# A hybrid decoder layer on eight cores: norm rows transposed by transfers instead of TensorE, and a score mask added by VectorE

## The edit

The rows of f2 (all tiles), mx (tiles 1 to 7) and f1 (tiles 2 to 7) are transposed by `dma_start_transpose` on ScalarE's queue, straight from `xn` into `xnT`; VectorE then multiplies `xnT` in place by the norm vector, after the post-norm steps of its point instead of before them. Some of those points move later (f2 of tiles 0 to 6; mx parts 2 and 3 of tiles 2 to 7). ScalarE waits for the earlier use of the `xnT` buffer before it issues. In tiles 2 to 6 the sliding-window scores start without the mask product, and VectorE adds the mask in the score banks ahead of the row maxima.

```diff
@@ -203,6 +203,7 @@
     rstd_done = sig("rstd_done")
     xn_done = sig("xn_done")
     tr_mm = sig("tr_mm")
+    tr_in = [sig("tr_in%d" % i) for i in range(2)]
     xnT_done = sig("xnT_done")
     gate_mm = sig("gate_mm")
     up_mm = sig("up_mm")
@@ -290,7 +291,7 @@
     for ti in range(NTILES):
         after = ("MEM", 0, 0, 0) if ti == 0 else ("MP", 0, 0, 0) if ti == 1 else ("MO", 0, ti - 1, 0)
         for s in range(3):
-            norm(("F", 0, ti, 25 + 2 * s), ("F", 0, ti, 26 + 2 * s), ("F", 0, ti, 27 + 2 * s) if s < 2 else after, "mx", ti, s)
+            norm(("F", 0, ti, 25 + 2 * s), ("F", 0, ti, 26 + 2 * s), ("F", 0, ti, 27 + 2 * s) if s < 2 else after if ti < 2 else ("MO", 0, ti - 1, 1), "mx", ti, s)
         for fi in range(2):
             for s in range(4):
                 AT["F", fi, ti, 24 + 2 * s].append(("post", "f1" if fi == 0 else "f2", ti, s))
@@ -302,14 +303,14 @@
         elif ti == 1:
             norm(("MP", 0, 0, 1), ("MP", 0, 0, 2), ("MP", 0, 0, 4), "mx", 1, 3)
         else:
-            norm(("MO", 0, ti - 1, 1), ("MO", 0, ti - 1, 2), ("MO", 0, ti - 1, 3), "mx", ti, 3)
+            norm(("MO", 0, ti - 1, 1), ("MO", 0, ti - 1, 2), ("MO", 0, ti - 1, 4), "mx", ti, 3)
         for s in range(4):
             AT["MO", 0, ti, s + 1].append(("post", "mx", ti, s))
         if ti < NTILES - 1:
             mp = [("MP", 0, ti + 1, g) for g in range(16)]
-            norm(("MO", 0, ti, 3), ("MO", 0, ti, 4), mp[2], "f2", ti, 0)
-            norm(("MO", 0, ti, 4), mp[0], mp[4], "f2", ti, 1)
-            norm(mp[0], mp[1], mp[7], "f2", ti, 2)
+            norm(("MO", 0, ti, 3), ("MO", 0, ti, 4), mp[5], "f2", ti, 0)
+            norm(("MO", 0, ti, 4), mp[0], mp[6], "f2", ti, 1)
+            norm(mp[0], mp[1], mp[8], "f2", ti, 2)
             norm(mp[2], mp[3], mp[10], "f2", ti, 3)
         else:
             for s in range(4):
@@ -356,6 +357,19 @@
             XBUF["f1", ti + 2] = b
             b = 1 - b
 
+    def by_dma(kind, ti, s):
+
+        return ti != S and (kind == "f2" or (kind == "mx" and ti > 0) or (kind == "f1" and ti > 1))
+
+    def xnT_before(kind, ti):
+
+        uses = list(XBUF)
+        n = uses.index((kind, ti))
+        k, t = [u for u in uses[:n] if XBUF[u] == XBUF[kind, ti]][-1]
+        if k == "mem":
+            return proj_mm, ("mem", 3)
+        return (proj_mm, (("g", 1), t)) if k == "mx" else (up_mm, (0 if k == "f1" else 1, t, NFC - 1))
+
 
     SEQ = []
 
@@ -516,6 +530,10 @@
         kind, s, j = unit(u)
         return slice(2 * j, 2 * j + 2) if kind == "swa" else slice(4, 6)
 
+    def masked_later(ti, u):
+
+        return 1 < ti < NTILES - 1 and unit(u)[0] == "swa"
+
     def first_block(ti, u):
         return unit(u)[0] == "swa" and ti == 0 and unit(u)[1] == 0
 
@@ -565,6 +583,8 @@
             key = (kind, ti, s)
             pn = rows(ti)
             no = pre_no(key)
+            if by_dma(*key):
+                return
             banks.claim(pe, "psb", (xnT_done, key))
             xn_done.wait_ge(pe, key)
             for kc in range(8):
@@ -587,13 +607,13 @@
                 k0 = s * 128 + (128 if first_block(ti, u) else 0)
 
                 m0 = 128 if first_block(ti, u) else 0
-                for kv in range(2):
+                for kv in range(0 if masked_later(ti, u) else 2):
                     pe.matmul(ps[:, sb_ + kv, 0:512 - m0], lhsT=ident[:], rhs=mask[:].rearrange("p a b c -> p (a b c)")[:, m0:512], start=True, stop=False)
                 for cl in range(2):
                     for kv in range(2):
                         pr = slice(kv * 64, (kv + 1) * 64)
                         m = pe.matmul(ps[:, sb_ + kv, cl * 256:cl * 256 + s * 128 + 256 - k0], lhsT=mixT[pr, 2 * j + cl, tc], rhs=kT[pr, k0:s * 128 + 256],
-                                      start=False, stop=cl == 1)
+                                      start=masked_later(ti, u), stop=cl == 1 or masked_later(ti, u))
             else:
                 if u == 2:
                     for c in range(2):
@@ -991,10 +1011,19 @@
             r = small3(0, no)[2]
             rstd_done.wait_ge(act, ("pre",) + key)
             old = pre_before(key, 2)
-            if old:
+            if old and by_dma(*old):
+                tr_in[no % 2].wait_ge(act, old)
+            elif old:
                 tr_mm.wait_ge(act, old)
             a = act.activation(out=xn[no % 2][0:pn], in_=x_of(key)[0:pn], func=AF.Copy, scale=r[0:pn])
             xn_done.then_inc(a, key)
+            if by_dma(*key):
+
+                last, event = xnT_before(kind, ti)
+                last.wait_ge(act, event)
+                xn_done.wait_ge(act, key)
+                a = act.dma_start_transpose(out=xnT[XBUF[kind, ti]][:, :, s * 128:(s + 1) * 128], in_=xn[no % 2][:])
+                tr_in[no % 2].then_inc(a, key, 16)
 
         def post(kind, ti, s):
             key = (kind, ti, s)
@@ -1274,14 +1303,18 @@
     def dve_program(dve):
         def take_xnT(kind, ti, s):
             key = (kind, ti, s)
-            tr_mm.wait_ge(dve, key)
             pn = rows(ti)
             if ti == S:
                 dst = xnT_s[:]
             else:
                 dst = xnT[XBUF[kind, ti]][:, :, s * 128:(s + 1) * 128]
             gain = bass.AP(cst, PRE_GAIN[kind] * 8, [[65, 128], [1, 8], [0, pn]])
-            i = dve.tensor_tensor(out=dst, in0=psb[:].rearrange("p (k c) -> p k c", k=8)[:, :, 0:pn], in1=gain, op=ALU.mult)
+            if by_dma(*key):
+                tr_in[pre_no(key) % 2].wait_ge(dve, key)
+                i = dve.tensor_tensor(out=dst, in0=dst, in1=gain, op=ALU.mult)
+            else:
+                tr_mm.wait_ge(dve, key)
+                i = dve.tensor_tensor(out=dst, in0=psb[:].rearrange("p (k c) -> p k c", k=8)[:, :, 0:pn], in1=gain, op=ALU.mult)
             xnT_done.then_inc(i, key)
 
         def post(kind, ti, s):
@@ -1318,6 +1351,11 @@
             w = 128 if first_block(ti, u) else 256
             sb_ = score_bank(ti, u)
             sc = ps[:, sb_:sb_ + 2, :].rearrange("p a (b w) -> p a b w", b=2)[:, :, :, 0:w]
+            if masked_later(ti, u):
+                whole = ps[:, sb_:sb_ + 2, :]
+                i = dve.tensor_tensor(out=whole, in0=whole, in1=bass.AP(mask, 0, [[512, 128], [0, 2], [1, 512]]), op=ALU.add)
+                max_done.then_inc(i, (ti, u, "mask"))
+                max_done.wait_ge(dve, (ti, u, "mask"))
             i = dve.tensor_reduce(out=halves(soft[:, k, 0, :]), in_=sc, axis=AX.X, op=ALU.max, negate=True)
             if kind == "swa":
                 max_done.then_inc(i, (ti, u, "scores"))
@@ -1483,11 +1521,14 @@
                 elif ev[0] == "scv":
                     s_norm()
                     s_conv()
-                elif ev[0] == "tr":
+                elif ev[0] == "tr" and not by_dma(*ev[1:]):
                     take_xnT(*ev[1:])
             for ev in AT[p]:
                 if ev[0] == "post":
                     post(*ev[1:])
+            for ev in AT[p]:
+                if ev[0] == "tr" and by_dma(*ev[1:]):
+                    take_xnT(*ev[1:])
 
         def in_slot(fi, ti, fc):
             key = (fi, ti, fc)
```

## The computation

```python
def rms_norm(x, g):
    y = x * lax.rsqrt(jnp.mean(x * x, axis=-1, keepdims=True) + EPS)
    return y * g
x = x + 0.5 * rms_norm(swiglu(rms_norm(x, ln_ffn1_pre), w_ffn1_in, w_ffn1_out), ln_ffn1_post)
xn = rms_norm(x, ln_mix_pre)
q_swa, k_swa, v_swa, q_mem, x_rnn, g_rnn = jnp.split(xn @ w_in, IN_SPLITS, axis=-1)
s = jnp.where(band, q_swa @ k_swa.T / 8, NEG)          # 128-wide sliding window, per block of 128
o = concat([sink_softmax(s) @ v_swa, softmax(q_mem @ mk.T / 8) @ mv, rg_lru(conv(x_rnn)) * gelu(g_rnn)])
x = x + rms_norm(o @ w_out, ln_mix_post)
x = x + 0.5 * rms_norm(swiglu(rms_norm(x, ln_ffn2_pre), w_ffn2_in, w_ffn2_out), ln_ffn2_post)
```

## Where the time went without the edit

| | |
|---|---|
| time, median of 3 runs | 2654.91 us (2613.4 to 2883.97) |
| the profiled execution: its own time, its span | 2622.36 us, 2620.3 us (slowest core 5; cores 2600.7 to 2620.3) |
| mean granted TensorE clock of the cores | 0.965 to 0.973 |
| TensorE products busy | 2431.6 us, 93% of the span, 13725 instructions |
| VectorE busy | 1181.7 us, 45% |
| ScalarE busy | 997.1 us, 38% |
| transfers | 402.37 MB, mean 154 GB/s |
| chain that ended last | TensorE 86%, ScalarE 5%, issue 3%, VectorE 3%, DMA 2% |

### Its profile

One profiled execution on the slowest core, in us unless ns is written; L12 is line 12 of the kernel. 1 busy time (PEld: TensorE's weight loads), 2 busy tenths in 40 slices (PEclk: granted clock), 3 DMA queues, 4 the chain that ended last, 5 costly groups with the idle time before them and its releaser, 6 DMA issues.

```text
span 2620.3 us, 40341 instructions; the slowest of 8 cores (2600.7 to 2620.3 us)
## 1 busy us (share of the span) xinstructions
PE 2431.6 (93%) x13725; PEld 1142.1 (44%) x13725; DVE 1181.7 (45%) x2017; ACT 997.1 (38%) x2041; POOL 217.7 (8%) x535
## 2 busy tenths in 40 slices
PE   4999875799999999999999999999999999999898
PEld 2444332454444444444444444444444444444343
DVE  1112246222654645445544645445554645457422
ACT  3112255321454524344334524344434524355311
POOL 2001112010001000100001000100001000100100
PEclk9999876899999999999999999999999999999999
DMA  9959886675725537354737537354735537343551
GB/s 222 215 84 144 145 183 110 160 146 177 225 75 177 162 122 215 118 163 137 222 100 208 156 123 220 115 167 137 218 105 173 157 110 236 100 150 117 139 147 59
DMA packets 109703, 402.37 MB, mean 154 GB/s; under 512 B 14080, under 2 KB 15008, under 8 KB 109120
## 3 DMA queue, kind: packets, MB, share of 16 engines
q1 hardware_dynamic: 98576, 351.78, 43.5%
q0 software_dynamic: 10208, 46.14, 12.5%
q10 hardware_dynamic: 720, 1.87, 0.3%
HBM read 399.92 MB, written 59.51 MB: 175 GB/s over the span
## 4 chain that ended last, share of the span: by engine, by line
PE 86%; ACT 5%; issue 3%; DVE 3%; DMA 2%; POOL 1%; SPq 0%; ACTq 0%; DVEq 0%; POOLq 0%
PE ps L788 45%; PE ps L823 23%; PE ps L896 5%; PE ps L867 4%; PE psb L571 2%; PE psb L612 2%; PE ps L591 1%; ACT xn L996 1%; DMA x_s<-x_sample 1%; PE ps L595 1%; PE ps L627 1%; ACT junk L983 1%; DMA xs<-mem_prompt 1%; PE ps L841 1%; ACT P L1020 1%
## 5 line engine op out<-in xcount | busy, mean ns | idle before, releaser
L788 PE MATMUL ps<-xnT,ring 128*128 128x512 bf16 x5632 | 1262.5, 382 | 3.3 <-DVE xnT L1284 1.8
L788 PEld LDWEIGHTS ps<-xnT,ring 128*128 128x128 bf16 x5632 | 541.1, 98 | 647.7 <-issue 36.3
L823 PE MATMUL ps<-ring,gT 128*128 128x512 bf16 x2640 | 583.7, 380 | 0.0
L823 PEld LDWEIGHTS ps<-ring,gT 128*128 128x128 bf16 x2640 | 255.6, 98 | 302.3 <-issue 5.8
L1179 ACT ACTIVATE th<-ps 128x512 f32<-128x512 f32 x264 | 158.1, 599 | 454.1 <-PE ps L788 439.2
L1498 DVE SCALAR_TENSOR_TENSOR th<-th,ps 128x512 f32<-128x512 f32 x264 | 181.4, 687 | 285.2 <-ACT th L1179 284.2
L1299 DVE TENSOR_TENSOR tmp<-ps,gpost 128x1024 f32<-128x1024 f32 (+1 forms) x99 | 121.0, 1223 | 356.5 <-ACT junk L1006 353.1
L1006 ACT ACTIVATE junk<-ps 128x1024 bf16<-128x1024 f32 (+1 forms) x99 | 101.3, 1023 | 460.7 <-PE ps L823 366.8
L1608 POOL TENSOR_TENSOR small<-small,cols 128x1 f32<-128x1 f32 (+1 forms) x200 | 40.4, 202 | 2123.4 <-ACT junk L1006 1459.2
L1502 DVE SCALAR_TENSOR_TENSOR gT<-th,ps 128x512 bf16<-128x512 f32 x264 | 181.7, 688 | 67.6 <-PE ps L788 52.9
L1020 ACT ACTIVATE P<-ps,soft 128x256 bf16<-128x256 f32 (+1 forms) x360 | 165.2, 474 | 93.3 <-DVE soft L1321 39.7
(11 more groups left out here) (221 smaller groups left out, 1611.5 us busy)
## 6 DMA issues: line engine op xcount, KB each, us to landing
ring<-scr_i SPq DMA_DIRECT2D x308, 512.0 KB, 7.6
ring<-scr_o SPq DMA_DIRECT2D x143, 512.0 KB, 5.5
ring<-scr_m SPq DMA_DIRECT2D x42, 512.0 KB, 7.4
x_res<-x_prompt SPq DMA_DIRECT2D x32, 512.0 KB, 15.6
y_prompt<-x_res SPq DMA_DIRECT2D x32, 512.0 KB, 2.7
ring<-scr_z SPq DMA_DIRECT2D x28, 512.0 KB, 5.6
xs<-x_prompt SPq DMA_DIRECT2D x24, 512.0 KB, 7.1
ring<-w_ffn_in POOLq DMA_DIRECT2D x22, 512.0 KB, 23.1
```

Source lines behind the costliest of these rows:

```text
L788: m = pe.matmul(ps[:, b, :], lhsT=slab(use(fi, ti), p)[:, kc % 4, k:k + 128], rhs=buf[:, kc, :], start=kc == 0, stop=kc == 7)
L823: m = pe.matmul(ps[:, b, :], lhsT=g_at(fi, ti, fc)[:, s * 128:(s + 1) * 128], rhs=slab(use(fi, ti), p)[:, fc % 2, half * 512:(half + 1) * ...
```

## Forecast, written ahead of the run

The prediction took TensorE to bound the kernel: 53 us (transposes), 24 us (mask) and 18 us (waits) gave 95 us, less a 20 us charge, so 75 us off 2622 us: 2547 us, range 2490 to 2670 us.

## Measured

The edit cost 4.5% of the run time.

| | before | after |
|---|---|---|
| median (lowest to highest) | 2635.43 us (2613.4 to 2883.97), 4 runs | 2733.34 us (2727.05 to 2741.09), 4 runs |
| ratio to before, 95% interval | | 1.0454 (1.0435 to 1.0473) |
| span of the profiled execution | 2620.3 us | 2729.3 us |
| granted TensorE clock of the cores | 0.965 to 0.973 | 0.935 to 0.942 |

Some runs of every kernel were disturbed and took longer: the medians here and with the experiments hold them, and the ratios are taken without them. The change makes the kernel 4.5% slower.

The account below looks back on a forecast made before the run.

Parts of the forecast that it names:

- TensorE bounds the kernel, and work taken from it comes off: From 1500 to 2000 us TensorE is busy 491 of 500 us, so work taken off it shortens the time unless new waits arise.
- the 18 us counted for them: Transposes on TensorE waited 25.1 us for ScalarE's scaled rows; 18 us of that was counted as gain.
- 53: Moving 84 transposed parts, 672 blocks at 0.079 us each, to the transfers takes 53 us off TensorE.
- 24 us for the mask products: Tiles 2 to 6: dropping 80 mask products from TensorE gains 24 us, with no charge for VectorE's added passes.
- 20 us for late landings and ScalarE's issuing: Charge of 20 us where landings near the gaps make a phase's first product wait, and for ScalarE's issuing.
- The tightest gap is f2's first part: The tightest new gap for a landing is f2's first part, five projection groups of eight products, about 9 us.
- The last tile exposes a whole landing once: Last tile: scaling, transfer and multiply precede the first product, exposing one whole landing, within the 20 us charge.
- The clock: TensorE's granted clock was read as 1.00 from 1500 to 2000 us; no term was given for it.
- The strongest rival: Slow or blocking transfers make some 20 phase starts wait 8 us or more, 160 us against 95: about 2690 us; chance 0.20.

## Afterwards

### Why the prediction was wrong

The prediction was 2547 us, 75 us off the profiled execution's 2622; the kernel became 4.5% slower, 2733 us. (F is a feed-forward, MP the projections, MO the output projection; f1, mx and f2 are the norms ahead of the first F, MP and the second F, each in four parts of 128 rows.)

The main cause: transposing transfers are issued where the sixteen DMA engines are already full of weight loads. There they land in 11.5 to 38 us (21 of the 84) against 3 to 10 us elsewhere, and VectorE and ScalarE, which work in order, stand until they land or until the issue is done, so TensorE starts the projections late. In five steady tiles TensorE waited 87 us for MP's first products, where it had waited for none. With nothing changed but the weight loads, held behind the transfers, the two parts issued in MO landed in 5.2 and 3.1 us instead of 16.7 and 14.9, and the loss shrank to 3.3%, since the held loads then made other work late. With that, and with the 16 other parts that met loads put back on TensorE, landings from 760 to 2340 us had a median of 3.1 us and the loss shrank from 4.5% to 1.2%, with 68 of the 84 transfers kept.

A second cause, about a third of the waits before MP, needs no collision. VectorE now takes the multiply of mx part 3 behind the last post-norm steps of MO. With the loads held, that part had landed before MO ended, and its multiply still ended 5.2 us after MO in each of tiles 2 to 7; before the change it was done 2.0 us ahead of MP's first product, which had no wait. So 5.7 us of the 15.5 to 22.1 us per tile would stay with transfers that land at once. No run moved the multiply back.

Point by point:

- *TensorE bounds the kernel, and work taken from it comes off.* Right between the collisions: from MP to the next MO a steady tile fell from 282.0 to 269.8 us. TensorE's waits for scaled rows ahead of its transposes (30.1 us from 802 to 2463 us) are gone, so the 18 us counted for them were there to be had. The blocks were priced too high: a group's busy time counts stretches that it shares with the products around it (before, the busy times of all lines add up to 2537 us, and TensorE was busy 2431.6). Six parts moved in a steady tile took 2.6 us off TensorE's busy time, 0.43 us each where 8 x 0.079 = 0.63 were counted. By that, 84 parts are 36 us and not 53.
- *24 us for the mask products.* The mechanism was right, the size too high: with the mask's change alone the time fell by 0.29% (0.17 to 0.42%), about 8 us. The 16 products of a tile were counted at 4.8 us; TensorE's busy time fell by 4.2 us and the tile's period by 2.9. No run shows a cost of VectorE's extra pass (1.22 us) by itself.
- *20 us for late landings and ScalarE's issuing.* This is the step that failed. MP's first products of tiles 2 to 7 waited 104.7 us in all, the first product of the last F 28.4 us, and tile 0's MO began 44.6 us later. The step took the mean DMA share of 0.50 over 500 us for room, and plain landings of 2.7 to 15.6 us as the bound. The same trace, read stage by stage, had the answer. In the kernel before, at the place where mx parts 2 and 3 would be issued (columns: busy time of TensorE, its loads, VectorE, ScalarE, GpSimd, then clock, DMA share, GB/s):

```profile
1984.00:1990.00 6.00, 5.89 (x33) 2.94 (x34) 2.93 (x4) 1.43 (x3) 0.47 (x3) 1.00 0.96 285
1990.00:1995.00 5.00, 5.00 (x25) 2.25 (x23) 3.95 (x4) 2.99 (x5) 2.95 (x5) 1.00 1.02 313
1995.00:2000.00 5.00, 5.00 (x31) 2.50 (x29) 4.43 (x4) 2.98 (x5) 1.48 (x4) 1.00 0.97 328
2000.00:2005.00 5.00, 2.81 (x36) 2.08 (x34) 4.24 (x6) 3.40 (x6) 1.90 (x4) 1.00 0.99 313
```

  For 20 us per tile the DMA engines had no room at all, and MO is only 14 us long. That the transfers came from ScalarE's queue and the loads from the sync engine's did not keep them apart. The Trainium skill (DMA: Bandwidth & Descriptors, section Issuing engines are not separate DMA queues) says that DMAs of all issuing engines run on the same 16 DMA engines and interleave; the trace agrees, with 16.7 and 14.9 us beside 14 loads and 5.2 and 3.1 us with these held back.
- *The tightest gap is f2's first part.* Wrong place. The tightest were mx parts 2 and 3, whose cover is MO itself (for part 3 there was none, as its multiply now stands behind the post-norm steps), and tile 1's mx parts, issued while the first weights stream in and multiplied by VectorE ahead of its work for tile 0's MP: they landed in 30 to 38 us and VectorE stood 69.4 us for them. Putting those four parts alone back on TensorE returned about 36 us, a third of the loss. When the mx parts of MO were put back as well, f2's first part did become the one that met the burst (13.7 us), and MP's products waited 43.0 us over six tiles for ScalarE, which the issues had held.
- *The last tile exposes a whole landing once.* Right: two landings of 18.4 and 11.5 us there, and TensorE waited 28.4 us before the first product of the last F; the stretch from MO to the end grew by 11.4 us.
- *The clock.* Not in the sum. After the waits before MP the granted clock was 0.50 to 0.59 (1.2 GHz for most of it) in the first 5 us of work. It is not why TensorE's busy time fell by 56 us where 77 (53 + 24) were counted: busy time at a lowered clock, times the share of the clock that was missing, comes to 57.0 us over the trace of before and 59.8 after (8.4 and 18.8 from tile 1's MO on). The prices per piece explain it, by estimate: 84 parts at 0.43 us and 80 mask products at 4.2 / 16 = 0.26 us are 57 us.
- *The strongest rival,* transfers that run slow or hold ScalarE or the weight loads, 2690 us at a 20% chance, was the right side and nearly the size. Of its three ways ScalarE's issue did hold it (up to 23.46 us), and a transfer took more of the engines than a plain one of its size; the weight loads did not suffer (their median landing went from 7.6 to 6.5 us), the transposed rows did.

What stays open: with only 36 parts left as transfers, those between the slots of F, the steady tile's period fell by 1.4 us where TensorE's busy time fell by 2.6, and no run says why. What the multiply behind the post-norm steps costs by itself was not tried either.

### What to carry to other kernels

Before moving work from a busy engine to the DMA engines, read the DMA share in the very stretch where the transfers will be issued, not its mean over stages: here 0.50 on average was 0.96 to 1.02 for the 20 us that mattered. A transfer that stands between a step and the next product needs cover as long as its landing beside the loads of that stage, and in-order engines that wait for it pass the delay to work that has nothing to do with it. Where that step stands in its engine's order counts too: here it was 5.2 us late with its rows already there. Taking one victim out of a burst lets the next one meet it, and holding the burst makes its own data late; both were seen here.

### What the runs showed of the hardware

- A transposing transfer of 128x1024 bf16 from SBUF to SBUF landed in 3.0 to 3.1 us alone, and its issue took 1.23 us of ScalarE's queue. With the DMA engines full the issue itself took longer, 1.7 to 8.1 us in MO of the steady tiles and 23.46 us at worst at the start, and ScalarE's next step began only when it was done.
- The 84 transfers added 88,704 packets under 512 B (14,080 to 102,784), 1,056 each. Their packets took 6.2% (6.5 - 0.3) of sixteen engines' 2729 us, about 2.0 us of all sixteen for each 256 KB, or 130 GB/s; the sync engine's loads and stores, 351.78 MB in 37.3%, ran at 345 GB/s by the same reckoning, which counts time spent in contention too. Where little else ran (836 to 841 us: a share of 0.27 at 52 GB/s) one transfer took 1.35 us of all sixteen, some 195 GB/s by estimate. The Trainium skill (Advanced Engine Details and Errata, section X-Bar Transpose (TRN2)) says that transposing DMAs are as fast as regular ones, with 350-400 GB/s expected; these rows do not agree for this size and place, and the measurement decides.
